# A two-layer hybrid decoder trunk: staging of the convolution matrices, and the order of the filler units

## What was changed

Three things. The nine pieces are built in other tiles (`gza`, `gzc`, `cin`, the `xr` buffers, `Pm`, `h01`, the `xl` buffers), and the waits on their stores move with them: GpSimd's `R`, ScalarE's `LT` and `qT` no longer wait, the loads into `xr` and `xl` do. Two `o` units move from SSD chunk 1 to chunk 2, and `cg0`, `ca0`, `cg1` from chunk 2 to chunk 1. Between attention chunks 2 and 3 (counted from 0; called the third and the fourth) `x10` moves to the later one, and `z3`, `z4` to the earlier one, with `pt6` ahead of `ct0`; the normalization of the convolution's output (`cn`) goes from the end of the third attention chunk to ahead of the eviction of `pt4`. VectorE scales half of the probabilities (`dve_P`) two units ahead of their `pt`, by the table.

```diff
 FILL_S = [
     [["o0"], ["o1"], ["q0"], ["o2"], ["o3"], ["q1"]],
-    [["o4"], ["o5"], ["q2"], ["o6"], ["o7"], ["yt0", "q3"]],
-    [["cg0"], ["ca0"], ["cg1", "ca1"], ["cg2"], ["ca2"], ["yt1", "cg3", "ca3"]],
+    [["o4"], ["o5"], ["q2"], ["cg0"], ["ca0"], ["yt0", "q3", "cg1"]],
+    [["o6"], ["o7"], ["ca1", "cg2"], ["ca2"], ["cg3"], ["yt1", "ca3"]],
     [["zc0"], ["zc1"], ["zc2"], ["zc3"], ["za0"], ["yt2", "za1", "za2", "za3"]],
 ]
 FILL_A = [
...
-    ["x9", "pv1", "x10", "c7", "z1", "c8", "pt4", "c9", "z2", "lr0", "pt5"],
-    ["x11", "pv2", "c10", "z3", "z4", "c11", "ct0", "ct1", "pt6", "z5", "ct2", "pt7", "ct3", "z6", "z7", "pv3"],
+    ["x9", "pv1", "z1", "c7", "z2", "c8", "pt4", "c9", "pt5", "lr0", "z3", "z4"],
+    ["x10", "pv2", "x11", "c10", "z5", "c11", "pt6", "ct0", "ct1", "z6", "pt7", "ct2", "ct3", "z7", "pv3"],
 ]
...
-        self.Mst = [self.R[:, 0, :], self.R[:, 1, :], V(self.gza, [[1, 2048]]), V(self.gzc, [[1, 2048]]),
-                    self.LT, V(self.qT, [[1, 2048]]), V(self.h01, [[1, 2048]]), V(self.Pm, [[1, 2048]]), V(self.cin, [[1, 2048]])]
+        xr, xl = self.xr_all.bitcast(BF16), [x.bitcast(BF16) for x in self.xl]
+        self.Mst = [V(self.gza, [[1, 2048]]), V(self.gzc, [[1, 2048]]), V(self.cin, [[1, 2048]]), V(xr, [[1, 2048]]),
+                    V(xr, [[1, 2048]], 2048), V(self.Pm, [[1, 2048]]), V(self.h01, [[1, 2048]]), V(xl[0], [[1, 2048]]),
+                    V(xl[1], [[1, 2048]])]
...
     def sp_xl(self, sp, use):
...
+            if n == 1:
+                self.kept(sp, self.layers[0], "M3")
+                self.kept(sp, self.layers[0], "M4")
...
     def pool_R(self, pool, n, p):
...
-        self.kept(pool, self.layers[0], "M0")
...
     def act_S(self, act, n, j):
...
-            self.kept(act, self.layers[0], "M2")
             self.then_inc(act.activation(out=self.LT[:, hh * 1024:(hh + 1) * 1024], in_=V(ps[:, 4, 0:1], [[1, 1024]]),
                                          func=AF.Exp), "LT")
...
     def dve_A(self, dve, n, a):
...
+            if u.name == "pt4" and n >= 0:
+                self.dve_cn(dve, n)
             self.dve_units(dve, [u])
...
-            if a == 2:
-                self.wait_ge(dve, "lnr", self.at("lnr", n, 1))
-                self.wait_ge(dve, "rel", 256 * (n + 1))
-                for q in range(4):
-                    self.then_inc(dve.tensor_scalar(out=self.cn[:, q, :], in0=self.cvt[:, q, :], scalar1=self.mv[:, q, 0:1],
-                                                    scalar2=self.rs4[:, 4 + q:5 + q], op0=ALU.subtract, op1=ALU.mult), "cn")
-                if m is not None:
-                    self.dve_fin(dve, m, 0)
+    def dve_cn(self, dve, n):
...
```

More of the change, by code:

```diff
@@ L388, in sp_unit @@
             self.sp_M(sp, u.i - 1)
-        if u.name == "zc0":
+        if u.name == "zc1":
             self.sp_rel(sp, dn)
@@ L417, in sp_xr @@
         if n == 0:
-            self.wait_ge(sp, "h", self.at("h", 0, 4))
+            self.kept(sp, self.layers[0], "M1")
+            self.kept(sp, self.layers[0], "M2")
         self.sp_mid(sp, n, j, [half])
@@ L858, in act_units @@
                 self.wait_ge(act, "oT", self.at("oT", dn, 0))
-                self.kept(act, self.layers[0], "M1")
+                self.kept(act, self.layers[0], "M0")
                 o = act.activation(out=self.gza[:, i, :], in_=pb, func=AF.Silu)
@@ L977, in act_S @@
             self.act_gs(act, n, j - 1)
-        for p in range(2 if j < 2 else 0, 5):
+        for p in range(2 if j < 2 else 0, 6):
+            if (j, p) in ((1, 5), (2, 5)) and n + 1 < self.N:
+                self.act_norm(act, n + 1, j - 1)
             self.act_units(act, self.gaps[(n, "S", j, p)])
-        if n + 1 < self.N and j in (1, 2):
-            self.act_norm(act, n + 1, j - 1)
-        self.act_units(act, self.gaps[(n, "S", j, 5)])
     def act_A(self, act, n, a):
@@ L1009, in act_A @@
                     self.unit_done(act, "ht3", n + 1)
-                self.kept(act, self.layers[0], "M3")
+                self.kept(act, self.layers[0], "M2")
                 for hd in range(4 * hf, 4 * hf + 4):
@@ L1066, in dve_units @@
                     self.unit_done(dve, "ct3", dn - 1)
-                self.kept(dve, self.layers[0], "M4")
+                self.kept(dve, self.layers[0], "M1")
                 self.then_inc(dve.scalar_tensor_tensor(out=V(self.cin[:, i, 0:1], [[128, 4], [1, 128]]),
@@ L1138, in dve_h @@
                     self.unit_done(dve, "pt7", dn - 2)
+                self.kept(dve, self.layers[0], "M2")
                 self.kept(dve, self.layers[0], "M3")
@@ L1335, in dve_A @@
                     self.then_inc(dve.bn_aggr(self.mv[:, q, :], self.bst[:, q, :]), "bn")
-            if a == 2:
-                self.wait_ge(dve, "lnr", self.at("lnr", n, 1))
-                self.wait_ge(dve, "rel", 256 * (n + 1))
-                for q in range(4):
-                    self.then_inc(dve.tensor_scalar(out=self.cn[:, q, :], in0=self.cvt[:, q, :], scalar1=self.mv[:, q, 0:1],
-                                                    scalar2=self.rs4[:, 4 + q:5 + q], op0=ALU.subtract, op1=ALU.mult), "cn")
-                if m is not None:
-                    self.dve_fin(dve, m, 0)
+    def dve_cn(self, dve, n):
+        self.wait_ge(dve, "lnr", self.at("lnr", n, 1))
+        self.wait_ge(dve, "rel", 256 * (n + 1))
+        for q in range(4):
+            self.then_inc(dve.tensor_scalar(out=self.cn[:, q, :], in0=self.cvt[:, q, :], scalar1=self.mv[:, q, 0:1],
+                                            scalar2=self.rs4[:, 4 + q:5 + q], op0=ALU.subtract, op1=ALU.mult), "cn")
+        if self.fin_of(n) is not None:
+            self.dve_fin(dve, self.fin_of(n), 0)
     def dve_D(self, dve, i):
@@ L1352, in dve_M @@
     def dve_M(self, dve, k):
-        if k >= 6:
+        if k in (5, 6):
             self.unit_done(dve, "ht3", 0)
```

## What the kernel has to compute

```python
def hybrid_mixer(h, w_in, ...):
    z, xbc, dt, q, k, v, conf = _split(h @ w_in, IN_SPLITS)
    z_ssd, z_attn, z_conf = _split(z, (SSD_WIDTH, ATTN_WIDTH, CONF_WIDTH))
    xs, Bs, Cs = _split(silu(causal_depthwise_conv(xbc, conv_w, conv_b)), ...)
    y = ssd_chunked(xs, softplus(dt + dt_bias), -exp(a_log), Bs, Cs) + d_skip * xs
    y_ssd = gated_group_rmsnorm(y, z_ssd, ssd_norm_w, SSD_GROUPS)
    y_attn = swa_gqa_sinks(q, k, v, sinks) * silu(z_attn)       # window 128
    ca, cg = _split(conf, (CONF_WIDTH, CONF_WIDTH))
    c = causal_depthwise_conv(ca * sigmoid(cg), dw_w, dw_b)     # 31 taps
    y_conf = silu(layernorm(c, ln_w, ln_b)) * silu(z_conf)
    return concatenate([y_ssd, y_attn, y_conf]) @ w_out

for i in range(DEPTH):
    x = x + hybrid_mixer(rmsnorm(x, norm_w[i]), ...)
```

## Baseline

| | before |
|---|---|
| time, median of 3 | 3047.38 us (3045.31 to 3051.23) |
| profiled execution: its time | 3043.43 us |
| its span, slowest core (all cores: 3020.0 to 3042.4) | 3042.4 us |
| TensorE matmul busy | 2629.8 us (86%) |
| VectorE busy | 2006.3 us (66%) |
| ScalarE busy | 1545.0 us (51%) |
| GpSimd busy | 488.5 us (16%) |
| DMA busy in the first four slices of 76 us | 9, 9, 7, 4 tenths |
| mean granted TensorE clock of the core | 0.95 |

### Profiler output for the unedited kernel

The page is one execution under the profiler, slowest core; times in us unless marked ns, Lnnn a source line. Parts: engine busy times, 40 slices in busy tenths (PEclk is TensorE's granted clock), DMA queues, the critical chain, the costliest instruction groups (busy, mean ns, idle before and its releaser), DMA issues.

```text
span 3042.4 us, 55512 instructions; the slowest of 8 cores (3020.0 to 3042.4 us)
## 1 busy us (share of the span) xinstructions
PE 2629.8 (86%) x17920; PEld 1395.6 (46%) x17920; DVE 2006.3 (66%) x3340; ACT 1545.0 (51%) x3261; POOL 488.5 (16%) x795
## 2 busy tenths in 40 slices
PE   4359897989899899998999999898998989899985
PEld 2125453444545445454444545454454544445442
DVE  6256666766667666666776666777667677766664
ACT  2145463554546545464554546465564646546352
POOL 2110212121121211211111020211102111110201
PEclk9689998999999999999999999999999999999997
DMA  9974556584665757554445454455555455555443
GB/s 204 169 205 163 172 169 166 198 211 165 182 175 178 188 189 189 181 164 175 147 177 179 166 181 144 176 178 212 198 170 194 158 184 197 211 185 184 165 169 139
DMA packets 141929, 544.17 MB, mean 179 GB/s; under 512 B 51248, under 2 KB 51376, under 8 KB 100272
## 3 DMA queue, kind: packets, MB, share of 16 engines
q1 hardware_dynamic: 122688, 451.47, 44.8%
q0 software_dynamic: 18960, 89.15, 12.8%
HBM read 508.04 MB, written 95.42 MB: 198 GB/s over the span
## 4 chain that ended last, share of the span: by engine, by line
PE 57%; DVE 11%; DMA 10%; ACT 10%; issue 9%; another core or an unknown queue 1%; SPq 0%; DVEq 0%; ACTq 0%; POOL 0%; POOLq 0%
PE ps L662 16%; PE ps L654 14%; PE ps L668 5%; DMA ring<-wbf 5%; PE ps L702 3%; PE ps L688 3%; DMA wbf<-ring 2%; ACT Pm L1013 2%; DVE sm L1299 2%; PE ps L785 1%; PE ps L806 1%; ACT junk L938 1%; PE ps L710 1%; PE ps L787 1%
## 5 line engine op out<-in xcount | busy, mean ns | idle before, releaser
L662 PE MATMUL ps<-hT,ring 128*128 128x512 bf16 x4224 | 988.0, 381 | 48.8 <-ACT gzc L864 18.3
L662 PEld LDWEIGHTS ps<-hT,ring 128*128 128x128 bf16 x4224 | 403.4, 98 | 515.8 <-issue 70.1
L654 PE MATMUL ps<-ring,yT 128*128 128x512 bf16 x2048 | 462.9, 380 | 0.0
L668 PE MATMUL ps<-ring,hT 128*128 128x512 bf16 x1024 | 272.9, 418 | 62.9 <-DVE xbcin L1093 51.4
L654 PEld LDWEIGHTS ps<-ring,yT 128*128 128x128 bf16 x2048 | 196.1, 98 | 229.1 <-issue 2.3
L1093 DVE CAST xbcin<-ps 128x512 bf16<-128x512 f32 x192 | 132.3, 692 | 186.4 <-PE ps L662 169.5
L1013 ACT ACTIVATE Pm<-ps,sm 128x256 bf16<-128x256 f32 x512 | 236.0, 482 | 21.1 <-DVE sm L1303 20.7
L559 POOL TENSOR_TENSOR S<-S,ea 128x1024 f32<-128x1024 f32 x64 | 126.8, 1980 | 732.6 <-ACT Sbf L949 504.1
L688 PE MATMUL ps<-xbcin,ring 128*128 128x512 bf16 x720 | 195.5, 396 | 53.0 <-DMA ring<-wbf 44.8
L971 ACT ACTIVATE LT<-ps 128x1024 bf16<-128x1024 f32 x128 | 130.9, 1023 | 195.2 <-PE ps L787 186.1
L886 ACT ACTIVATE xbcT<-ps,pv 128x512 bf16<-128x512 f32 x192 | 132.1, 688 | 176.7 <-PE ps L688 175.1
(11 more groups left out here) (181 smaller groups left out, 4390.0 us busy)
## 6 DMA issues: line engine op xcount, KB each, us to landing
ring<-wbf SPq DMA_DIRECT2D x298, 1024.0 KB, 6.8
xmid<-xr POOLq DMA_DIRECT2D x128, 256.0 KB, 3.9
xl<-xmid SPq DMA_DIRECT2D x64, 512.0 KB, 6.4
ring<-wbf SPq DMA_DIRECT2D x30, 768.0 KB, 5.9
wbf<-wpack POOLq DMA_DIRECT2D x88, 256.0 KB, 7.5
xr<-x SPq DMA_DIRECT2D x64, 256.0 KB, 10.0
xr<-xmid SPq DMA_DIRECT2D x64, 256.0 KB, 9.4
y<-xl POOLq DMA_DIRECT2D x32, 512.0 KB, 3.8
```

The source lines that it names most:

```text
L654: m = pe.matmul(ps[:, bank, :], lhsT=yT[:, 8 * q + mi, cs], rhs=w3[:, mi, :], start=(q == 0 and mi == 0), stop=(q == 1 and mi == 7))
L662: m = pe.matmul(ps[:, bank, :], lhsT=s3[:, kc, c0:c0 + 128], rhs=hT[:, kc, :], start=(kc == 0), stop=(kc == 7))
L668: m = pe.matmul(ps[:, bank, :], lhsT=hT[:, kc, j * 128:(j + 1) * 128], rhs=s3[:, kc, :], start=(kc == 0), stop=(kc == 7))
```

## On the chip

Faster: a run takes 0.84% less time than it did.

The kernel after takes 3019.52 us (median of four runs, 3018.53 to 3030.67) against 3047.24 us: ratio 0.9916, 95% interval 0.9891 to 0.9941. It is 28 us faster. Some executions ran in a slower state, with all cores of a die at a lower granted clock; times here are those of the other executions, of which the kernel before with a small `R`, further on, had only one. The profiled execution has a span of 3018.4 us, and a mean granted TensorE clock of 0.943 to 0.946 on the eight cores, where the kernel before had 0.950 to 0.954.

The account below looks back on a forecast made before the run. TensorE, busy 86% of the span, sets the pace, so the time can fall only by what it waits for. The terms 65 + 17 + 5 = 87 us gave 2960 us, range 2915 to 3025.

Parts of the forecast that it names:

- SSD term: SSD chunk 2: longer `o` units cover the chain of decay matrix and GLU; 16.7 us of `sig` waits go, about 17.
- attention term: Fourth attention chunk: TensorE's waits for `x11`'s eviction and `pt6`'s probabilities; a little over half of 122 us returns, about 65.
- The start: First step: the 33.32 us wait for `R` vanishes, but TensorE waits longer for the next step's x; 5 us.
- way to be slower: Earlier weight casts delay the x load; VectorE, given `x10`, is later for `pt6`, `pt7`: about 3065 us; chance of slower 0.10.

## Review

### Why the prediction was wrong

I forecast 2960 us (2915 to 3025) and a gain of 87 us in three terms: 65 in the attention chunks, 17 in the SSD chunks, 5 at the start. The kernel took 3019.5 us: faster, within the range, but by 28 us, a third of the sum. In the two profiled executions the attention phases gave 22.8 us, the SSD phases 2.1 (22.6 won, 20.5 lost) and the start 0.1; the rest lost 1.1.

**Main cause of what was measured.** The gain comes from the two tables: with the attention table and the early `cn` alone the kernel took 3023.8 to 3029.9 us, ratio 0.993 (0.991 to 0.995), and with the SSD table alone the ratio was 0.9955 (0.993 to 0.998); with the new tiles for the matrix pieces alone it was 1.0003. Their intervals overlap, so which table gave more is not settled. The gain is small above all because in the fourth attention chunk VectorE stands still in each step while GpSimd builds `R`, before and after: TensorE reaches `pt6` sooner now, and stands there until `R` is done. In 15 steps `pt` waits 92.8 us, where it waited 47.3. With GpSimd's build of `R` cut to 4 of 128 columns these waits fell to 23.2 us and the kernel after took 2929.8 to 2935.3 us; the same cut in the kernel before left 3038.6. (The cut leaves the SSD decays out of all steps but the first.) Without the collision the change is worth about 108 us (3038.6 less 2930.3, the former from one run), with it 28. The smaller second cause, x rows that are loaded late, cost 33 us more and is told under the SSD term.

**The attention term (65 us): the step that failed.** I wrote that in the fourth chunk TensorE waits twice, a `z` unit for the eviction of `x11` and `pt6` for its scaled probabilities, because VectorE comes late, still having `cn` to do; and that moving `cn` ahead would bring a little over half of 122 us back. The first wait, 51.4 us, is gone, as forecast; but `z3` and `z4` moved together with `cn` in every run, so how much of it was `cn` is not shown. For the second wait, `pt6`'s, the reason was wrong. The trace of the kernel before has it:

```profile
1041.10 7.17 POOL L516 TENSOR_TENSOR R<-selm,xs_tm 128x2048 bf16<-128x2048 bf16 x2
1041.36 7.59 DVE L1285 TENSOR_SCALAR Pm<-Pm,sm 128x256 bf16<-128x256 bf16 x4
```

The four scalings for `pt6`, 0.87 us elsewhere, were held by GpSimd's `R`: in the kernel before by half of `R` in 10 steps (3.8 us) and by all of it in 5 (7.6 to 8.0 us), in the kernel after by all of it in 15 of 15 (7.6 to 8.1 us). In those 10 steps the other half of `R` held the small sum ahead of the scalings, 0.16 us elsewhere, as in this one:

```profile
1398.45 7.16 POOL L516 TENSOR_TENSOR R<-selm,xs_tm 128x2048 bf16<-128x2048 bf16 x2
1398.86 3.21 DVE L1046 TENSOR_TENSOR sm<-sm 128x4 f32<-128x4 f32 x1 [0.24 <-ACT sm L1016]
...
1402.45 3.83 DVE L1285 TENSOR_SCALAR Pm<-Pm,sm 128x256 bf16<-128x256 bf16 x4
```

So in both kernels VectorE stood for the whole of `R` in every step. GpSimd starts `R` after it has copied the tail of `x11`, and VectorE scales after it has evicted `x11`, so one event releases both. `pt6` waited 2.3 to 3.9 us a step before; it waits 5.6 to 6.1 now, since TensorE reaches it sooner. I had also counted all 71.0 us of `pt` waits to this chunk, though 23.7 of them lie in the last step. At the two places TensorE waited 98.7 us in 15 steps; 92.8 are still there, all in the second. I took VectorE instructions that last four to nine times too long for a VectorE that comes late. Lateness was not all wrong: with `R` cut in the kernel before, `pt6` no longer waited for its scaling, but `pt7` then waited 1.3 to 3.1 us a step and `x11` as before, and only some 10 us came back.

The Trainium skill (SBUF — State Buffer, section "Who interferes with whom") says that a copy, cast or `tensor_scalar` of VectorE in a two-port mode and a GpSimd instruction exclude each other for a whole instruction, and that the one that issued first holds the ports. The rows agree with the exclusion: in both kernels a scaling, some 0.28 us when alone, lasts until an instruction of `R` is done. They bear out the rule of who holds only in part. In the kernel before, `R` is recorded 0.26 us ahead of the scaling (1041.10 and 1041.36 above) and the scaling waits, as the rule has it. In the kernel after, two of the four scalings pass, and the third is recorded 0.27 us ahead of `R` and waits all the same:

```profile
1050.33 7.53 DVE L1288 TENSOR_SCALAR Pm<-Pm,sm 128x256 bf16<-128x256 bf16 x1
1050.60 3.61 POOL L521 TENSOR_TENSOR R<-selm,xs_tm 128x2048 bf16<-128x2048 bf16 x1
```

No run here put the scaling in another mode, so the port itself is named by that page and not by a measurement.

**The SSD term (17 us).** The waits for `sig` did go, and with them most of 18.3 us for `gzc` and 11.0 us for the masked decay (1.2 and 2.4 us are left); the eight later phases fell by 22.6 us. The term counted no cost, and that was its fault: I missed what else hung on the order of the table. The second pair of x rows is issued at `cg2` in the sync queue's order, and with `o7` moved into chunk 2 the weight loads that wait for it stand ahead. That made six phases of the first layer 20.5 us longer. With only that issue moved to `cg1`, the kernel after took 2986.1 us, 33 us less, and the six phases 521.7 us instead of 547.9. The later steps issue the rows just as late, but there the first of the pair lands 8.6 to 10.1 us after the issue instead of 11.6 to 15.9, and ScalarE stands for them at most 0.9 us instead of 2.1 to 6.5; why it lands faster there was not tested.

**The start (5 us).** Right as a mechanism: I wrote that TensorE would arrive earlier and wait longer. With the wait of 33 us for `R` gone it waits 35.3 us for the weights of `q` and then for the same x rows, and the first attention phase starts at 240.2 us instead of 240.3. The gain is nothing rather than 5.

**The way to be slower** that I named, VectorE later still for `pt6` and `pt7`, did happen at `pt6`; I had given it the wrong reason (`x10` in that chunk) and it did not eat the whole gain.

### What to carry to other kernels

Before a wait is put down to an engine that comes late, read how long that engine's last instructions ran against the same instructions elsewhere: busy time that grows without more instructions can be a wait inside the instruction, and here moving work about did not shorten it, but brought TensorE to it sooner. When filler units are moved, list also what the transfer queues issue at those units: in a queue that takes its transfers in program order, a load that waits for a moved unit holds everything behind it.

### What the runs showed of the hardware

Four VectorE `TENSOR_SCALAR` of 128x256 bf16 took 0.87 us alone and 7.6 to 8.1 us beside two GpSimd `TENSOR_TENSOR` of 128x2048 bf16, 7.17 us together. Of one sum ahead of them, a `TENSOR_TENSOR` of 128x4 f32, the same holds: 0.16 us alone, 3.2 to 3.5 us beside one of the two. The profile counts that as VectorE busy: the 512 scalings went from 175.5 to 215.7 us with not one instruction more, and to 114.2 us with the small `R`. All of VectorE's busy time fell from 2045.0 to 1943.2 us with the small `R` in the kernel after, and from 2006.3 to 1914.3 in the kernel before. Between the kernels before and after the sum tells less: of the 39 us that it grew, the scalings are 40 up and the small sum 30 down.

TensorE pays for such a wait twice. The view by stretches of the kernel after, around a wait of 6.13 us of `pt6` that ends at 1058.20 (length, busy time of each engine with its instructions, granted clock, DMA share, GB/s):

```profile
1050.50:1058.20 7.70, 1.57 (x8) 0.52 (x6) 7.55 (x2) 2.97 (x4) 7.25 (x3) 0.91 0.82 306
1058.20:1063.40 5.20, 5.20 (x24) 2.71 (x25) 3.17 (x9) 1.45 (x2) 0.00 (x0) 0.50 0.01 3
1063.50:1068.00 4.50, 4.41 (x44) 2.90 (x43) 4.13 (x5) 2.65 (x5) 0.00 (x0) 0.98 0.20 27
```

In the 5.2 us behind the wait the granted clock is 0.50, the lower of the two levels (1.2 GHz), and eight matmuls of a `z` unit take 3.62 us; then it is 0.98 and they take 1.89. The kernel before paid this too: the `z` unit behind its `pt6` took 3.33 us where the wait was 3.46. With the small `R` in the kernel after it took 1.89 us in all 15 steps. The cores' mean granted clock was 0.950 to 0.954 before, 0.943 to 0.946 after, and 0.956 to 0.961 with the small `R` in the kernel after. But the fall from before to after is not this chunk's: with the attention table and the early `cn` alone the clock was 0.952 to 0.955, with the SSD table alone 0.943 to 0.948, and the clock's record has 37 us at the lower level in the first layer's six SSD phases after and none there before.
